# State-space scan of a hybrid decoder block: decay differences by VectorE from cumulated sums, in place of four matmuls per head

## What was changed

The cumulated sums exist already in `per_head` (negated, tokens in partitions). Before the loop PE now transposes them to heads in partitions (two matmuls into `pair_d`), ACT copies them back with their sign turned and stores them, 64 KB, to a DRAM scratch `cum_dram`. In each group POOL issues one load of the group's row of 8 x 256 values, broadcast to all 128 partitions (1 MB in SBUF), into `cum_row`. DVE forms min(cum[t] - cum[s], past) straight into `mix_t`, two instructions a head, where `past` is a constant of 3e38 with -1e30 where s is later than t. ACT applies one exponential of 384 columns a head, in place. The four matmuls and the two masking ones of each head go, with their operands `da_g`, `cum_rhs1`, `future_r` and `ident_r`, and four of seven constants.

```diff
@@ -128,10 +128,8 @@
     ident = sb("ident", [P, P])
-    ident_r = sb("ident_r", [P, P], F32R)
     cum_rhs0 = sb("cum_rhs0", [P, 3, P], F32R)
-    cum_rhs1 = sb("cum_rhs1", [P, 2, P], F32R)
-    future_r = sb("future_r", [P, P], F32R)
+    past = sb("past", [P, 3 * P])
     tri = sb("tri", [P, P])
@@ -216,7 +214,6 @@
     per_head_g = sb("per_head_g", [P, 5, GH])
-    da_g = sb("da_g", [P, 4, GH], F32R)
     gain_g = sb("gain_g", [P, 4])
@@ -227,6 +224,9 @@
     yt_lo = sb("yt_lo", [P, 4, T], F32R)
+    cum_heads = sb("cum_heads", [SH, T])
+    cum_row = sb("cum_row", [P, GH, T])
+    cum_dram = nc.dram_tensor("cum_dram", (SG, GH * T), F32, kind="Internal").ap()
@@ -366,7 +372,7 @@
         U_ssm = U_attn + J * J_U
-        G_U, G_ACT, G_DVE = 12, 10, 2
+        G_U, G_ACT, G_DVE = 4, 2, 2
         sf_act_g, sf_dve_g = sf_act_j + J * J_ACT, sf_dve_j + J * J_DVE
@@ -379,7 +385,7 @@
-        N_CONSTS = 7
+        N_CONSTS = 3
         CQ_AT = (4, 5)
@@ -526,7 +532,7 @@
             steps.mark(pool.memset(keep_c[:, :], 0.0))
-            steps.mark(pool.memset(keep[:, 0:P], 0.0))
+            steps.mark(pool.memset(past[:, :], FAR))
             steps.mark(pool.iota(iota_i[:, :], pattern=[[1, PK]], base=0, channel_multiplier=0))
@@ -537,15 +543,12 @@
             steps.mark(select(keep_c[:, P:3 * P], [[-1, T]], P, 1, NEG))
-            steps.mark(select(keep[:, 0:P], [[1, P]], 0, -1, NEG))
+            for b in (0, 2):
+                steps.mark(select(past[:, b * P:(b + 1) * P], [[1, P]], 0, -1, NEG))
             steps.mark(pool.tensor_copy(iota16[:, :], iota_i[:, :]))
             steps.wait()
-            pool.tensor_copy(ident_r[:, :], ident[:, :]).then_inc(consts, 1)
             for i, t in enumerate((tri, ones, ones)):
                 pool.tensor_copy(cum_rhs0[:, i, :], t[:, :]).then_inc(consts, 1)
-            for i in range(2):
-                pool.tensor_copy(cum_rhs1[:, i, :], tri[:, :]).then_inc(consts, 1)
-            pool.tensor_copy(future_r[:, :], keep[:, 0:P]).then_inc(consts, 1)
@@ -564,16 +567,18 @@
             bc_pairs = bc_t[:, :, :].rearrange("p (k g) t -> p k g t", k=2)
+            pool.wait_ge(cum_stored, 16)
             with pool.Fori(0, SG) as g:
...
                 pool.wait_ge(small_free_dve, g * G_DVE + sf_dve_g)
+                pool.dma_start(cum_row[:, :, :].rearrange("p h t -> p (h t)"),
+                               cum_dram[bass.ds(g, 1), :].broadcast_to([P, GH * T])).then_inc(cum_landed, 16)
                 pool.tensor_copy(conv_g[:, :, :], taps[:, :, bass.ds(g * 4, 4)]).then_inc(group_ready, 1)
...
                 pool.tensor_copy(per_head_g[:, :, :], per_head[:, :, bass.ds(g * GH, GH)]).then_inc(group_ready, 1)
-                pool.tensor_copy(da_g[:, :, :], da_split[:, :, bass.ds(g * GH, GH)].bitcast(F32)).then_inc(group_ready, 1)
                 pool.tensor_copy(gain_g[:, :], columns[:, bass.ds(g * 4 + (5 * CC + KC), 4)]).then_inc(group_ready, 1)
-                pool.wait_ge(group_ready, g * 5 + 5)
+                pool.wait_ge(group_ready, g * 4 + 4)
@@ -815,6 +820,10 @@
+            act.wait_ge(cum_turned, 1)
+            act.activation(cum_heads[:, :], pair_d[0:SH, 0, 0:T], ACT.Copy, scale=-1.0).then_inc(cum_copied, 1)
+            act.wait_ge(cum_copied, 1)
+            act.dma_start(cum_dram.rearrange("g (h t) -> (g h) t", h=GH), cum_heads[:, :]).then_inc(cum_stored, 16)
             act.wait_ge(acc_free_dve, af_dve_y)
@@ -830,20 +839,17 @@
                 done(act, at(KP - 1))
-                act.wait_ge(group_ready, g * 5 + 1)
+                act.wait_ge(group_ready, g * 4 + 1)
                 for c in range(4):
...
                                    scale=conv_g[:, TAPS - 1, c:c + 1]).then_inc(conv_biased, 1)
-                act.wait_ge(group_ready, g * 5 + 5)
+                act.wait_ge(group_ready, g * 4 + 4)
                 for k in range(4):
...
-                        full(use(i))
-                        act.activation(mix_t[:, i, 0:2 * P], small[:, i % 2, 0:2 * P], ACT.Exp,
-                                       bias=per_head_g[:, 0, i:i + 1])
-                        act.activation(mix_t[:, i, 2 * P:3 * P], small[:, i % 2, 2 * P:3 * P], ACT.Exp,
-                                       bias=per_head_g[:, 1, i:i + 1]).then_inc(small_free_act, 1)
+                        act.wait_ge(delayed, g * GH + (i + 1))
+                        act.activation(mix_t[:, i, :], mix_t[:, i, :], ACT.Exp).then_inc(decayed, 1)
                     if k == 3:
@@ -1224,13 +1230,24 @@
                 conv_taps(x_ch, B, g * 4 + (4 * J + 4))
+                dve.wait_ge(group_ready, g * 4 + 4)
+                dve.wait_ge(cum_landed, g * 16 + 16)
+                for i in range(GH):
+
+                    dve.scalar_tensor_tensor(mix_t[:, i, 0:2 * P], cum_row[:, i, :], per_head_g[:, 0, i:i + 1],
+                                             past[:, 0:2 * P], ALU.add, ALU.min)
+                    dve.scalar_tensor_tensor(mix_t[:, i, 2 * P:3 * P], cum_row[:, i, P:2 * P],
+                                             per_head_g[:, 1, i:i + 1], past[:, 2 * P:3 * P],
+                                             ALU.add, ALU.min).then_inc(delayed, 1)
+                    if i % 4 == 3:
+                        tick(at(KP + i // 4))
                 dve.wait_ge(cb_full, g + 1)
-                dve.wait_ge(group_ready, g * 5 + 5)
                 for k in range(4):
-                    tick(at(KP + k))
+                    if k >= 2:
+                        tick(at(KP + k))
                     for i in (2 * k, 2 * k + 1):
-                        dve.wait_ge(small_free_act, g * G_ACT + (sf_act_g + i + 1))
+                        dve.wait_ge(decayed, g * GH + (i + 1))
                         dve.scalar_tensor_tensor(mix_t[:, i, 0:2 * P], mix_t[:, i, 0:2 * P], per_head_g[:, 2, i:i + 1],
@@ -1644,6 +1661,10 @@
+
+            for t in range(NT):
+                ins = transpose_to(pair_d[0:SH, 0, t * P:(t + 1) * P], per_head[:, t, :])
+            ins.then_inc(cum_turned, 1)
             with pe.Fori(0, SG) as g:
@@ -1655,8 +1676,9 @@
-                pe.wait_ge(group_ready, g * 5 + 5)
+                pe.wait_ge(group_ready, g * 4 + 4)
                 pe.wait_ge(acc_free_dve, g * 5 + af_dve_g)
+                pe.wait_ge(cum_copied, 1)
                 pe.matmul(pair_d[:, 0, 0:2 * P], bc_g[:, 0, 0:P], bc_g[:, 1, :], start=True, stop=True)
@@ -1664,29 +1686,15 @@
                     pieces(at(KP), range(k, k + 1), BANK, A)
-                    for i in ((2 * k, 2 * k + 1) if k < 4 else ()):
-
-                        if i >= 2:
-                            act_free(i - 1)
-                        o = small[:, i % 2, 0:3 * P]
-                        for part_, (ta, tb) in enumerate(((0, 1), (2, 3))):
-                            pe.matmul(o, da_g[:, ta, i:i + 1].broadcast_to([P, P]),
-                                      cum_rhs0[:, :, :].rearrange("p a b -> p (a b)"), start=part_ == 0, stop=False)
-                            pe.matmul(o[:, P:3 * P], da_g[:, tb, i:i + 1].broadcast_to([P, P]),
-                                      cum_rhs1[:, :, :].rearrange("p a b -> p (a b)"), start=False, stop=False)
-                        pe.matmul(o[:, 0:P], ident_r[:, :], future_r[:, :], start=False, stop=False)
-                        pe.matmul(o[:, 2 * P:3 * P], ident_r[:, :], future_r[:, :], start=False,
-                                  stop=True).then_inc(small_full, 1)
                     if k == 5:
...
                         for t in range(NT):
-                            act_free(7 + t)
                             for c in range(4):
...
                 pe.wait_ge(mixed_t, g * GH + GH)
-                act_free(10)
+                act_free(2)
                 for i in range(GH):
```

More of the change, by code:

```diff
@@ L333, in hybrid_block @@
         mixed_t = sem("mixed_t")
+        cum_turned = sem("cum_turned")
+        cum_copied = sem("cum_copied")
+        cum_stored = sem("cum_stored")
+        cum_landed = sem("cum_landed")
+        delayed = sem("delayed")
+        decayed = sem("decayed")
         skip_ready = sem("skip_ready")
@@ L853, in _ @@
                 for t in range(NT):
-                    full(use(8 + t))
+                    full(use(t))
                     act.activation(x_tok[:, t, :], small[:, t, :], ACT.Copy).then_inc(small_free_act, 1)
@@ L867, in _ @@
                 for r in range(2):
-                    turn_hi(use(10 + r), r, yt_hi, gain_g, 2 * r)
+                    turn_hi(use(2 + r), r, yt_hi, gain_g, 2 * r)
                 for k in range(6, 9):
```

## What the kernel has to compute

```python
cum = jnp.cumsum(dtc * a_neg, axis=1)
diff = cum[:, :, None, :] - cum[:, None, :, :]
decay = jnp.exp(jnp.where(causal[None, :, :, None], diff, -jnp.inf))
cb = jnp.repeat(jnp.einsum('btgn,bsgn->btsg', cc, bc), SSM_HEADS_PER_GROUP, axis=-1)
y_intra = jnp.einsum('btsh,bshp->bthp', cb * decay * dtc[:, None, :, :], xc)
```

## Baseline

| | us |
|---|---|
| median of 3 runs | 2766.89 (2762.41 to 2767.75) |
| profiled execution, span from first to last instruction | 2763.9 |
| state-space loop | 402 to 1215 |
| a group of it | 103.5 |
| PE busy | 1378.2 (50% of the span) |
| DVE busy | 2181.4 (79%) |
| ACT busy | 756.9 (27%) |
| POOL busy | 1095.1 (40%) |

### Its profile

The page is one execution under the profiler, slowest core; times in us unless marked ns, Lnnn a source line. Parts: engine busy times, 40 slices in busy tenths (PEclk is TensorE's granted clock), DMA queues, the critical chain, the costliest instruction groups (busy, mean ns, idle before and its releaser), DMA issues.

```text
span 2763.9 us, 26883 instructions
## 1 busy us (share of the span) xinstructions
PE 1378.2 (50%) x8087; PEld 1221.7 (44%) x8087; DVE 2181.4 (79%) x2799; ACT 756.9 (27%) x1081; POOL 1095.1 (40%) x622
## 2 busy tenths in 40 slices
PE   7899999999999999999860000000000000000000
PEld 6799888988988988978860000000000000000000
DVE  5888546566566566575789899999999999999998
ACT  4456455545545545545430000000000000000000
POOL 1000011001001001040137876777777777777774
PEclk9799999999999999999985555555555555555555
DMA  5244555555555555565689999999999999999998
GB/s 181 77 152 152 167 168 166 148 172 167 148 171 167 149 169 167 151 211 189 234 327 371 377 421 400 391 409 403 379 402 391 396 403 400 389 389 398 401 403 319
DMA packets 209723, 765.40 MB, mean 277 GB/s; under 512 B 18776, under 2 KB 53904, under 8 KB 143248
## 3 DMA queue, kind: packets, MB, share of 16 engines
q0 software_dynamic: 74432, 541.10, 48.8%
q1 hardware_dynamic: 134832, 223.61, 26.0%
q10 hardware_dynamic: 416, 0.16, 0.0%
HBM read 762.70 MB, written 2.10 MB: 277 GB/s over the span
## 4 chain that ended last, share of the span: by engine, by line
PE 45%; DVE 42%; issue 8%; DMA 2%; POOL 2%; ACT 1%; DVEq 0%; ACTq 0%; POOLq 0%; SPq 0%
DVE x L1395 18%; DVE slots L1373 16%; PE accA L1462 5%; PE accA L1463 5%; PE accA L1464 5%; PE accB L1462 4%; PE accB L1464 4%; PE accB L1463 4%; PE accB L1454 3%; PE accB L1456 3%; PE accB L1455 3%; PE small L1472 1%; POOL slots L624 1%; PE pair_d L1454 1%; PE pair_d L1456 1%
## 5 line engine op out<-in xcount | busy, mean ns | idle before, releaser
L965 DVE TENSOR_TENSOR w_lo<-w_raw,w_hi 128x1024 fp32r<-128x1024 f32 (+1 forms) x420 | 521.2, 1251 | 348.5 <-ACT w_hi L648 346.9
L1395 DVE SCALAR_TENSOR_TENSOR x<-slots,share,x 128x2048 f32<-128x2048 f32 x256 | 602.1, 2352 | 21.7 <-DMA slots<-in_peer_v_dram,eid 9.9
L624 POOL DMA_INDIRECT slots<-in_peer_v_dram,eid x256 | 524.2, 2048 | 212.0 <-DVE dots L1373 130.2
L624 POOL DMA_INDIRECT slots<-in_peer_u_dram,eid x256 | 466.6, 1823 | 298.2 <-PE accB L1456 116.2
L1373 DVE CUSTOM_DVE_ANT_0 slots<-slots,h 128x2048 f32<-128x2048 f32 x256 | 572.6, 2287 | 13.5 <-DMA slots<-in_peer_u_dram,eid 9.1
L648 ACT ACTIVATE w_hi<-w_raw 128x1024 fp32r<-128x1024 f32 (+1 forms) x420 | 441.1, 1057 | 411.1 <-PE accB L1464 139.7
L946 ACT ACTIVATE gelu<-dots 128x16 f32<-128x16 f32 x16 | 3.5, 216 | 1230.7 <-DVE dots L1373 1230.7
L580 POOL TENSOR_TENSOR y_skip<-x_tok,per_head_g 128x512 f32<-128x512 f32 x16 | 24.2, 1535 | 473.5 <-ACT x_tok L855 473.5
L1462 PE MATMUL accA<-w_hi,act_hi 128*128 128x512 f32 x352 | 143.8, 409 | 6.8 <-DVE act_lo L1011 3.6
L1454 PE MATMUL accB<-act_hi,w_hi 128*128 128x256 f32 x512 | 145.0, 283 | 1.3 <-ACT ya L814 1.3
L1456 PE MATMUL accB<-act_hi,w_lo 128*128 128x256 f32 x512 | 144.8, 283 | 0.0
(11 more groups left out here) (356 smaller groups left out, 3515.0 us busy)
## 6 DMA issues: line engine op xcount, KB each, us to landing
w_raw<-in_w_in_dram SPq DMA_DIRECT2D x168, 512.0 KB, 3.5
w_raw<-in_w_in_dram SPq DMA_DIRECT2D x128, 256.0 KB, 3.5
w_raw<-in_w_o_ssm_dram SPq DMA_DIRECT2D x64, 512.0 KB, 3.8
w_raw<-in_w_o_attn_dram SPq DMA_DIRECT2D x32, 512.0 KB, 4.0
w_raw<-in_w_out_dram SPq DMA_DIRECT2D x32, 512.0 KB, 4.2
w_raw<-in_w_peer_q_dram SPq DMA_DIRECT2D x32, 512.0 KB, 4.1
w_raw<-in_w_uq_dram SPq DMA_DIRECT2D x8, 512.0 KB, 5.5
w_raw<-in_w_ukv_dram SPq DMA_DIRECT2D x8, 512.0 KB
```

Of the source, the lines that this page charges most:

```text
L624: pool.indirect_dma_start(slots[:, slot, :], None, table, bass.IndirectOffsetOnAxis(ap=eid[:, t, k:k + 1], axis=0)).then_inc(gathered[slot ...
L965: dve.tensor_tensor(w_lo[:, slot, :, 0:w], w_raw[:, slot, :, 0:w], w_hi[:, slot, :, 0:w].bitcast(F32), ALU.subtract).then_inc(lo_split, 1)
L1395: dve.scalar_tensor_tensor(x1[:, t, :], slot, share[:, t, k:k + 1], x1[:, t, :], ALU.mult, ALU.add).then_inc(slot_free, 1)
```

## Forecast, written ahead of the run

The state-space groups were taken as bound by PE's matmuls, fed by DVE's w_lo. Loop -18.1, before group 0 +0.95, start -0.7 sum to -17.8 us against span 2763.9; less 3.0 from the median, 2749.1 us, range 2739 to 2762.

## On the chip

The edit hardly moved the run time (-0.48%).

The change runs in 2750.66 us (median of 5, 2746.95 to 2759.22), the kernel before in 2766.58 (median of 5, 2762.41 to 2767.75): a ratio of 0.9952, 95% interval 0.9937 to 0.9968. That is 0.5% faster, 15.9 us; forecast were 2749.1 and a gain of 17.8. The profiled execution's span went from 2763.9 to 2749.0, 14.9 us.

A forecast was written before the change was run, and what follows sets the result against it.

The forecast's parts named there:

- 3.0 us above the profiled span: Whole kernel: the earlier runs' median exceeded the profiled span 2763.9 by 3.0 us; the same offset was assumed after.
- PE's removed matmuls: Gate block of each state-space group: four pairs of heads' decay matmuls go, 6.6 us a group, 53 over 8, if nothing replaces them.
- DVE's new steps: Behind the convolution, delaying z5 (sixth of gate pieces z0 to z7): 0.65 us a head, leaving 2.26 us gain a group.
- rival 1: DVE's new steps run at half rate with two SBUF sources: 3.4 us more a group, 2776 us in all; chance 4%.
- Three stalls: Gate block: PE waits for DVE's w_lo ahead of z3, z4 and z5, 2.2, 0.9 and 0.95 us a group.
- a sign of being right: Gate block: full clock, listed with three w_lo waits, a 101.2 us group and new steps 0.39 and 0.26 apart.
- a sign of being wrong: Gate block: a clock of 0.5 near z3 to z5, listed with steps of 0.8 us or more, among others.
- The rival that named it: Gate block: stalls let PE's clock fall; group gains 1.4 us (fall in z3) or loses 0.4 (z5), 2756 to 2771; 6%.
- ACT costs nothing: Gate block: ACT's exponentials wait for DVE and delay the hi parts of z4 to z6, covered by DVE's lateness; no cost.
- The broadcast load costs nothing: Each group: POOL's 1 MB load lands with 30 us to spare; weight delay taken as nothing, upper end 0.7 us a group.
- Before group 0: ACT's added copy, wait and DMA issue delay the fourth w_lo, slack nil: +0.95 us once (0.6 to 1.5).
- Start: Kernel start: ACT waits for the last constant; four of seven casts go, one taken back: -0.7 us, nothing at worst.

The follow-up runs named there:

- e_early_heads: Against the changed kernel: DVE's new steps moved from behind the convolution to behind the last four x pieces, splits in their old places; 2715.62 us, ratio 0.9812.
- e_before_half: Against the kernel before: two of each head's four decay matmuls, those with low parts of da_g, left out, DVE untouched; 2751.91 us, ratio 0.9939.
- e_more_steps: Against the changed kernel: one more 256-column DVE step per head behind the convolution, into a spare buffer nothing reads; 2775.78 us, ratio 1.0027.
- e_stall_only: Against the changed kernel: new steps early, behind the last x pieces, and eight spare 256-column steps behind the convolution; 2743.87 us, ratio 0.9916.
- e_tick_first: Against the changed kernel: each weight split (w_lo) moved ahead of its four heads' steps, new steps still behind the convolution; 2744.79 us, ratio 0.9915.
- e_two_loads: Against the changed kernel: POOL issues the 1 MB broadcast load twice a group, DVE waiting for both; 2749.23 us, ratio 0.9938 to the kernel before.

## Review

### Why the prediction was right, and where it was not

The sum was -17.8; the two traces show -14.8, of which +2.0 is in places where the change adds nothing to the path (1.1 and 0.9). That the forecast of 2749.1 lies within 1.6 us of the median is in part luck: it took the median to lie 3.0 us above the profiled span, and it lies 1.7 above. By its steps:

1. *PE's removed matmuls, 6.6 us a group.* Right: 6.65 in e_early_heads, where nothing takes their place, and 2.32 for a third of them in e_before_half.
2. *DVE's new steps, 0.65 us a head, on the chain to z5.* Right: 0.39 and 0.26 from start to start, 11.41 us of chain against 11.36. A group gains 2.2 by its length (forecast 2.26), over the loop -17.5 against -18.1. The choice of the start-to-start distance over the duration is what e_more_steps bears out.
3. *The half rate of the page as rival 1.* Not so: with both tensors in SBUF a 256-wide step takes 0.39, as the form that reads PSUM does, and it costs 0.13 us more than a 128-wide one, 1.0 ns a column, near the 1.10 of w_lo. The Trainium skill, Vector Engine (DVE) Microarchitecture Reference, section "Points that are easy to get wrong", has two non-bf16 SBUF sources halve the throughput; for this operation in f32 the trace disagrees.
4. *Three stalls.* In the three groups with a full clock all were right in size: 2.08, 0.75 and 0.7 by the rows are 2.24, 0.91 and 0.86 with the 0.16 that a row leaves out, against 2.2, 0.9 and 0.95. In the other five the first was the same and the two behind it were nearly gone.
5. *The clock.* Here a step missed. A full clock was written as a sign of being right, and one of 0.5 near z3 to z5 as a sign of being wrong; it fell in five groups of eight, after 2.08 us of idle. The rival that named it had 6% and priced it at 0.9 us a group even where the later stalls absorb it. It cost nothing in the change: z3 took PE 4.45 us from start to start instead of 2.8, the waits of 0.75 and 0.7 behind it shrank to 0 and 0.15, and z5 started at DVE's time. The rival took 2.7 us of loss from a stretch of 5.4 us at half clock; here the stretch was shorter (matmuls 0.43 apart from 622.02 to 625.01), and e_stall_only has the loss as 1.6, less than the 1.8 that the two later stalls could take. So the time came out right although this step did not. The Trainium skill, TensorE: Matmul & The Clock Gate, section "Why this matters for your kernels", advises against idle gaps over about 3 us between bursts of matmuls, and the prediction read 2.2 us as harmless by it. The traces disagree: they show falls after 2.08, 2.62 and 3.66 us, none in the groups of e_tick_first with at most 0.81, and none after 1.07 us ahead of group 0.
6. *ACT costs nothing.* Right in the change. The order of e_tick_first is where its exponentials begin to count.
7. *The broadcast load costs nothing.* Right in the loop, as e_two_loads shows, though not because it leaves the weights alone: ACT waits for them 5.8 us in six groups where before it did not, inside its slack. With two loads group 0 is 1.0 us longer. The load landed in 7.3 us (median), long before DVE wants it.
8. *Before group 0, +0.95.* +0.85, with the mechanism as forecast: ACT's copy and issue go through w_hi and w_lo to PE before the fourth piece.
9. *Start, -0.7.* Mis-sized: -0.16. The step counted what POOL no longer does, four casts, and took all of it to lie on the path. But POOL stands still for some 2 us while DVE's long operation runs, and what it does ahead of that moment is hidden. Only what stands behind it counts: five casts (1.2 us) before, four (0.98 us) now.

### What to carry to other kernels

Work moved from the engine that is the bound to one with idle time is worth its whole size only if it is put in that idle time: here the same 5.2 us of DVE's a group brought 2.2 us a group where they stood on the path to the next weights, and 6.65 where DVE was waiting anyway. Price an instruction on a chain by the distance between starts, and a stall by what waits behind it: a lower clock whose loss ends in a later wait costs nothing (the change), the same one without that wait costs all of it (1.6 us in e_stall_only). Removing work ahead of a moment that another engine sets removes no time: four casts fewer at the start brought 0.16 us and not 0.7.

### What the hardware showed that I had not expected

 - TensorE's clock fell to 0.50 (1.2 GHz) after idle stretches of 2.08 us in five of eight groups and after 2.62 us in four of eight, with the same work ahead of each; the same stretches left it full in the other groups. In the group shown matmuls were 0.43 us apart from 622.02 to 625.01, and 0.23 again from 625.40 on.
 - POOL's work stood nearly still during DVE's custom operation over 128x2048 (2.29 us): two selects took 2.81 us instead of 0.8 to 0.9, and in the kernel before one cast took 2.35 instead of 0.29.
 - A load of one row of 8 KB from DRAM, broadcast to 128 partitions, took 7.3 us from issue to landing beside the stream of weights, and a second one straight behind it 10.2.
